# Hybrid SSD and expert layer: x transposed unscaled, one more place for early weight chunks, and the last expert pair loaded by halves

**Profiler page.** How to read it: one execution, slowest core, us unless ns; L and a number is a source line. 1 busy time by engine, 2 the same in 40 slices (tenths; PEclk the granted TensorE clock), 3 DMA queues, 4 the chain that set the end, 5 groups by cost and what they waited for, 6 DMA issues and landing times.

```text
span 1147.1 us, 13589 instructions
## 1 busy us (share of the span) xinstructions
PE 1063.0 (93%) x5480; PEld 533.0 (46%) x5480; DVE 352.5 (31%) x556; ACT 200.8 (18%) x290; POOL 56.6 (5%) x63
## 2 busy tenths in 40 slices
PE   7999999899999899989898989889998989898986
PEld 7999987543434243434343434343434333334332
DVE  5988886331212121212121212121212121212111
ACT  4646455200001010101000000000000000000001
POOL 1001047000000000000000000000000000000000
PEclk9999999899999999999999999999999999999998
DMA  9675589899999999999999999999999999999994
GB/s 275 232 228 168 183 310 396 302 359 385 427 428 427 429 429 429 427 428 427 429 429 430 429 429 427 428 427 429 429 430 429 429 427 428 427 429 429 428 413 152
DMA packets 60065, 441.50 MB, mean 385 GB/s; under 512 B 6528, under 2 KB 29180, under 8 KB 35132
## 3 DMA queue, kind: packets, MB, share of 16 engines
q1 hardware_dynamic: 57980, 436.87, 92.6%
q0 software_dynamic: 464, 3.69, 0.8%
q10 hardware_dynamic: 1584, 0.43, 0.2%
HBM read 439.90 MB, written 1.06 MB: 384 GB/s over the span
## 4 chain that ended last, share of the span: by engine, by line
PE 57%; DMA 34%; DVE 5%; issue 2%; SPq 1%; ACT 1%; POOL 0%; DVEq 0%; ACTq 0%; POOLq 0%
PE ps L1743 35%; DMA ring<-in_w_gate_up 34%; PE ps L1728 6%; PE ps L1495 2%; PE ps L1489 2%; PE ps L1490 2%; PE ps L1821 2%; PE ps L1644 1%; PE ps L1645 1%; PE ps L1648 1%; DVE wlo L1010 1%; PE ps L1859 1%; PE ps L1815 1%; DVE work L1065 1%; PE ps L1439 1%
## 5 line engine op out<-in xcount | busy, mean ns | idle before, releaser
L1743 PE MATMUL ps<-ring,work 128*64 128x512 f32 x3040 | 690.2, 605 | 63.3 <-DMA ring<-in_w_gate_up 57.2
L1743 PEld LDWEIGHTS ps<-ring,work 128*64 128x64 f32 x3040 | 225.4, 139 | 501.6 <-issue 483.1
L1360 DVE TENSOR_SCALAR work<-ps 128x512 f32<-128x512 f32 x32 | 22.1, 692 | 434.1 <-PE ps L1743 433.6
L927 ACT ACTIVATE work<-work 128x512 f32<-128x512 f32 x32 | 20.2, 630 | 532.9 <-DVE work L1360 531.4
L1385 DVE TENSOR_TENSOR work<-work,ps 128x512 f32<-128x512 f32 x60 | 41.3, 688 | 223.5 <-PE ps L1859 223.5
L1489 PE MATMUL ps<-xg,whi 128*128 128x256 f32 x336 | 83.2, 285 | 0.0
L1490 PE MATMUL ps<-xg,whi 128*128 128x256 f32 x336 | 82.4, 283 | 0.0
L1728 PEld LDWEIGHTS ps<-work 128*128 128x128 f32 x512 | 63.8, 199 | 14.6 <-issue 14.6
L1728 PE MATMUL ps<-work 128*128 128x128 f32 x512 | 68.4, 287 | 0.7 <-DVE work L1306 0.7
L763 ACT ACTIVATE whi<-work 128x1024 fp32r<-128x1024 f32 x58 | 58.2, 1051 | 52.3 <-PE ps L1495 40.2
L1489 PEld LDWEIGHTS ps<-xg,whi 128*128 128x128 f32 x336 | 64.5, 192 | 0.5 <-issue 0.5
(11 more groups left out here) (232 smaller groups left out, 629.2 us busy)
## 6 DMA issues: line engine op xcount, KB each, us to landing
ring<-in_w_gate_up SPq DMA_DIRECT2D x123, 2048.0 KB, 26.8
ring<-in_w_down SPq DMA_DIRECT2D x59, 2048.0 KB, 26.8
work<-in_w_in SPq DMA_DIRECT2D x22, 1024.0 KB, 5.6
work<-in_w_out SPq DMA_DIRECT2D x8, 1024.0 KB, 5.0
ring<-in_w_down SPq DMA_DIRECT2D x8, 1024.0 KB, 7.9
ring<-in_w_gate_up SPq DMA_DIRECT2D x6, 1024.0 KB, 26.0
ring<-acum_scratch POOLq DMA_DIRECT2D x1, 2048.0 KB, 10.4
work<-in_w_gate_up SPq DMA_DIRECT2D x1, 2048.0 KB, 17.3
```

The source lines that it names most:

```text
L1360: sent(dve.tensor_scalar(gate[:, n * 512:n * 512 + 512], ps[:, n, :], LIMIT, None, ALU.min), gate_ready, i * 2 + (n + 1))
L1743: mm = pe.matmul(ps[a * 64:a * 64 + 64, bank, :], lhs[:, a * 64:a * 64 + 64], w[a], start=first, stop=last, skip_group_check=True)
```

**Old kernel.**

| what | us |
|---|---|
| median of 3 runs | 1147.55 (1146.79 to 1147.62) |
| the profiled execution's own time | 1148.83 |
| its span | 1147.1 |
| TensorE matmul busy | 1063.0 (93%) |
| VectorE / ScalarE busy | 352.5 (31%) / 200.8 (18%) |
| moved by DMA | 441.50 MB, mean 385 GB/s |
| chain that ended last: TensorE / DMA / VectorE | 57% / 34% / 5% |

**Reference program.**

```python
xn = rms_norm(h, norm1_w)
h = h + mixer_block(xn, w_in, ...)          # projections, state-space scan, short conv, w_out
xn = rms_norm(h, norm2_w)
logits = xn @ w_router + b_router           # top 4 of 32, gates = softmax of the four
# for every expert e, with the tokens that chose it:
gu = xb @ w_gate_up[e] + b_gate_up[e]       # 1024 -> 2 x 1024
gate, up = minimum(gu[:, :1024], 7), clip(gu[:, 1024:], -7, 7)
hid = (up + 1) * (gate * sigmoid(1.702 * gate))
out = hid @ w_down[e] + b_down[e]           # 1024 -> 1024
h = h + (out * g)                           # at the rows of those tokens
return rms_norm(h, final_norm_w)

def rms_norm(x, w):
    return x * rsqrt(mean(x * x, -1) + 1e-5) * w
```

**Patch.** It has three parts. x is transposed as soon as it is loaded, without the scale; a product of ones with the two diagonals spreads the row scales over all partitions (`rms_ps`), ScalarE copies them to SBUF, and VectorE multiplies each of the eight tiles by the scales and by `norm1_w` while it copies it. The place `chunk0` takes chunks 0, 9 and 18, and what lay there (`xsel[1]`, `final_row`, two of `squares`) lies elsewhere; chunks 9 to 12 are loaded by halves, and chunk c up to 26 waits for chunk c - 9, later ones for c - 8. In the last pair the third gate and up step, and the first down step, are loaded as two halves for both experts, and the last down step in another cut; the products follow that order.

```diff
-        HALVED = (9, 10, 11)
+        REUSED = 9
+        AGAIN = 18
+        HALVED = (9, 10, 11, 12)
+        def first_slot(c):
+            return max(c - 1, 0)
+        def second_slot(c):
+            return (c - 2) % RING
+        def ring_slot(c):
+            return (c - 3) % RING
...
-                    sp.wait_ge(upper_done, 2)
-                    load_halved(9, 0)
-                    sp.wait_ge(chunk_done, 2)
-                    load_halved(9, 1)
-                    sp.wait_ge(upper_done, 4)
-                    load_halved(10, 0)
-                    load_halved(11, 0)
-                    sp.wait_ge(chunk_done, 3)
-                    load_halved(10, 1)
-                    sp.wait_ge(chunk_done, 4)
-                    load_halved(11, 1)
-                    for c in range(12, RING + 1 + 2 * CHUNKS):
-                        if c == EARLY + RING:
-                            continue
+                    for c in (9, 11):
+                        for half, done_ in ((0, upper_done), (1, chunk_done)):
+                            sp.wait_ge(done_, c - 8)
+                            load_halved(c, half)
+                            sp.wait_ge(done_, c - 7)
+                            load_halved(c + 1, half)
+                    for c in (13, *range(15, 27)):
+                        sp.wait_ge(chunk_done, c - 8)
+                        load_chunk(0, c, first=True)
+                    for c in range(27, RING + 3 + 2 * CHUNKS):
                         sp.wait_ge(chunk_done, c - RING + 1)
                         load_chunk(0, c)
...
+                def load_rows(first_c, first_sem):
+                    for half in range(2):
+                        for c in range(first_c, first_c + 2):
+                            slot = ring_slot(c)
+                            sp.wait_ge(chunk_done, done + (t * 2 * CHUNKS + c - RING + 1))
+                            e, step = PAIRS * 2 - 2 + c % 2, c % CHUNKS // 2
+                            cols = slice(half * 2048, half * 2048 + 2048)
+                            src = w_gate_up[e, 512:768, :] if step < 4 else w_down[e, 0:512, :]
+                            sp.dma_start(ring[:, slot, cols], src.rearrange("(p k) n -> p (k n)", p=P)[:, cols])\
+                                .then_inc(ring_full[slot] if half else first_sem, 16)
+                load_rows(2 * CHUNKS - 8, last_rows)
...
-                for c in range(2 * CHUNKS - 4, 2 * CHUNKS - 2):
-                    sp.wait_ge(chunk_done, done + (t * 2 * CHUNKS + c - RING + 1))
-                    load_chunk(t * 2, c)
-                for part_, (rows_, cols) in enumerate(((slice(0, 4), slice(0, 512)), (slice(0, 2), slice(512, 1024)),
+                load_rows(2 * CHUNKS - 4, last_down)
+                for part_, (rows_, cols) in enumerate(((slice(0, 2), slice(0, 1024)), (slice(2, 4), slice(0, 512)),
                                                        (slice(2, 4), slice(512, 1024)))):
...
+            act.wait_ge(rms_ps, 1)
+            act.activation(gcs[:, 0:T], ps[:, 1, 0:T], ACT.Copy).then_inc(rms_taken, 1)
...
-            act.wait_ge(chan_ready, 1)
-            for k in range(KD - 2, KD):
-                act.wait_ge(xT_ps, k // 2 + 1)
-                act.activation(xnT[:, k, :], ps[:, 4 + k // 2, (k % 2) * T:(k % 2) * T + T], ACT.Copy,
-                               scale=chan[:, R_N1 + k:R_N1 + k + 1]).then_inc(xT_act, 1)
...
+            dve.wait_ge(rms_taken, 1)
             def take_xT(b):
                 dve.wait_ge(xT_ps, b + 1)
-                dve.tensor_tensor(xnT[:, 2 * b:2 * b + 2, :], ps[:, 4 + b, :].rearrange("p (k t) -> p k t", k=2),
-                                  spread(chan[:, R_N1 + 2 * b:R_N1 + 2 * b + 2], 2, T), ALU.mult)\
-                    .then_inc(xT_dve, 1)
+                for k in (2 * b, 2 * b + 1):
+                    ins = dve.scalar_tensor_tensor(out=xnT[:, k, :], in0=ps[:, 4 + b, (k % 2) * T:(k % 2) * T + T],
+                                                   scalar=chan[:, R_N1 + k:R_N1 + k + 1], in1=gcs[:, 0:T],
+                                                   op0=ALU.mult, op1=ALU.mult)
+                ins.then_inc(xT_dve, 1)
...
-                if n == 2:
-                    take_xT(2)
-                    dve.wait_ge(xT_dve, 3)
+                if n >= 2:
+                    take_xT(n)
+                dve.wait_ge(xT_dve, n + 1)
...
-            spin(3, 1)
+            spin(2, 1)
+            for t in range(TT):
+                pe.wait_ge(x_loaded[t], 16)
+                for k in range(KD):
+                    mm = pe.transpose(ps[:, 4 + k // 2, (k % 2) * T + t * P:(k % 2) * T + t * P + P],
+                                      h[:, t, k * P:k * P + P], ident[:, :])
+                    if t and k % 2:
+                        mm.then_inc(xT_ps, 1)
...
                 pe.wait_ge(diag_ready, t + 1)
-                for k in range(KD):
-                    mm = pe.matmul(ps[:, 4 + k // 2, (k % 2) * T + t * P:(k % 2) * T + t * P + P],
-                                   h[:, t, k * P:k * P + P], diag[:, t, :], start=True, stop=True)
-                    if t and k % 2:
-                        mm.then_inc(xT_ps, 1)
+                mm = pe.matmul(ps[:, 1, t * P:t * P + P], ones[:, :], diag[:, t, :], start=True, stop=True)
+            mm.then_inc(rms_ps, 1)
...
-                    by_part = step == 1 and last_of is not None
+                    by_part = last_of is not None
...
+                    for n, kk in ([(n, r + kk) for r in (0, 2) for n in range(2) for kk in range(2)] if by_part else
+                                  [(n, kk) for n in range(2) for kk in range(4)]):
```

More of the change, by code:

```diff
@@ L241, in hybrid_layer @@
         wr = work[:, 17408:17664].rearrange("p (k n) -> p k n", k=KD)
-        xsel = [work[:, c:c + 1024].rearrange("p (k j) -> p k j", k=KD) for c in (0, 12288)]
+        xsel = [work[:, c:c + 1024].rearrange("p (k j) -> p k j", k=KD) for c in (0, 6144)]
         gate = work[:, 1024:2048]
@@ L250, in hybrid_layer @@
         weighted = (work[:, 0:1024], hid)
-        squares = (gate[:, 0:512], gate[:, 512:1024], work[:, 12288:12800], work[:, 12800:13312])
-        final_row = work[:, 6144:7168]
+        squares = (gate[:, 0:512], gate[:, 512:1024], work[:, 13312:13824], work[:, 13824:14336])
+        final_row = work[:, 12288:13312]
         sel = work[:, 7168:7424].rearrange("p (t j) -> p t j", t=TT)
@@ L287, in hybrid_layer @@
         chunk0_full = sem("chunk0_full")
+        last_rows = sem("last_rows")
         last_upper = sem("last_upper")
@@ L290, in hybrid_layer @@
         last_middle = sem("last_middle")
+        last_down = sem("last_down")
         ring_full = [sem(f"ring_full{s}") for s in range(RING)]
@@ L294, in hybrid_layer @@
         upper_done = sem("upper_done")
-        upper_full = [sem(f"upper_full{c}") for c in range(3)]
+        upper_full = [sem(f"upper_full{c}") for c in range(4)]
         out_stored = sem("out_stored")
@@ L302, in hybrid_layer @@
         diag_ready = sem("diag_ready")
+        rms_ps = sem("rms_ps")
+        rms_taken = sem("rms_taken")
         hi_pool = sem("hi_pool")
@@ L310, in hybrid_layer @@
         xT_dve = sem("xT_dve")
-        xT_act = sem("xT_act")
         dt_ps = sem("dt_ps")
@@ L500, in load_halved @@
             def load_halved(c, half):
[L502 to L505, removed]
+                slot = second_slot(c)
+                dst, full = (chunk0, chunk0_full) if c == REUSED else (ring[:, slot, :], ring_full[slot])
+                e, cols = c // CHUNKS * 2 + c % 2, slice(half * 2048, half * 2048 + 2048)
+                sp.dma_start(dst[:, cols], chunk_rows(e, c % CHUNKS // 2)[:, cols])\
+                    .then_inc(full if half else upper_full[c - HALVED[0]], 16)
             def load_chunk(pair, c, first=False):
@@ L513, in load_chunk @@
                 step = c % CHUNKS // 2
-                slot = (c - 1) % RING
+                slot = (first_slot if c < REUSED else second_slot if c < AGAIN else ring_slot)(c) if first else ring_slot(c)
                 dst, full = ring[:, slot, :], ring_full[slot]
-                if first and c == 0:
+                if first and c in (0, AGAIN):
                     dst, full = chunk0, chunk0_full
@@ L522, in load_pass @@
                 if not first:
-                    for c in range(RING + 1):
+                    for c in range(RING + 3):
                         sp.wait_ge(chunk_done, done + (c - RING + 1))
@@ L544, in load_pass @@
                 with sp.Fori(1 if first else 0, PAIRS // 2 - 1) as t:
-                    for c in range(RING + 1, RING + 1 + 2 * CHUNKS):
+                    for c in range(RING + 3, RING + 3 + 2 * CHUNKS):
                         sp.wait_ge(chunk_done, done + t * (2 * CHUNKS) + (c - RING + 1))
@@ L548, in load_pass @@
                 t = PAIRS // 2 - 1
-                for c in range(RING + 1, 2 * CHUNKS - 6):
+                for c in range(RING + 3, 2 * CHUNKS - 8):
```

(82 more changed lines are left out.)

**After the run.** Run time stayed within half a per cent, down by 0.43%.

The changed kernel takes 1141.86 us (median of 5 runs, 1140.9 to 1143.91) against 1147.55 us (1146.71 to 1149.05), a ratio of 0.9957 with a 95% interval of 0.9943 to 0.9970. It is 5.7 us faster; 7.5 were forecast, and the time lies in the range.

The account below looks back on a forecast made before the run. From about 270 us on the weight stream, at 429 GB/s, was taken to bound the kernel. 1147.55 - 4.9 - 3.2 + 0.5 = 1140.0 us, range 1136.5 to 1144.0.

Parts of the forecast that it names:

- first term: Entry to the experts: one more 2.1 MB chunk fits the hole where the weight stream waits for places; 4.9 us gained.
- the later waits stay where they are: Experts' entry, after the filled hole: later waits do not move, since every later chunk is then one further on.
- second term: Last pair of experts: loads by halves in product order move the end from 1134.4 to about 1131 us; 3.2 us gained.
- a lowered clock: Strongest way to no gain: stream waits from chunk 27, last products start on a lowered clock; with head's loss, 1148.0 us.
- the last quarter follows the stream's last bytes: End of the last pair: only the last quarter's 8 products, 1.9 us, come after the stream's last bytes near 1126.7 us.
- third term: Head: VectorE scales eight tiles, 3.6 us, instead of three pairs at 0.67 us, starting earlier but ending later; 0.5 us lost.

**Why the prediction was right in its total and wrong in two of its places.**

**The main cause of the faster time** is the ninth place for weight chunks, kept until the weight stream is never short of places again, at chunk 26. With the change whole but chunks 13 and 15 to 26 waiting as with eight places, the time was 1147.36 us against 1141.86: the 5.5 us that this takes away are nearly all of the gain over 1147.55. The change lets the stream move 366 GB/s instead of 331 over the 56 us from 214 us on, 1.96 MB more. From 270 to 1040 us it runs at 428 GB/s in both kernels, so those 4.6 us stay won to the end. The Trainium skill's page "DMA: Bandwidth & Descriptors", section "Where 436 GB/s comes from", puts the ceiling of the ports at 435 GB/s; the trace agrees, with 428 in the long middle of the kernel. The same section of the Trainium skill says that for transfers between HBM and SBUF the HBM side binds, at about 358 GB/s; these loads from HBM ran at 428, and the measurement decides.

**The size of the first term held, its place did not.** The prediction credited 4.9 us because one more chunk fits into the hole in the stream at 220 to 232 us. The hole is indeed filled, from 206 GB/s to 381. But with chunks 9 to 11 loaded at the old points, and 12 right behind them, the hole came back (227 GB/s) and the time was 1142.84 us, only 1.0 more: the stream caught up at 241 to 250 us, 434 GB/s against the change's 291. And with the hole filled but only eight places for the later chunks, the stream stood at 35 GB/s at 258 to 264 us and all of the gain was lost. The step that failed is that filling the hole is what wins the chunk. What wins it is how far ahead the loads may be at the last wait, whichever of the earlier holes takes the bytes. That the later waits stay where they are held in sum, because the change keeps the place for those chunks: from 241 to 270 us the stream moved 346 GB/s before and 340 after.

**The second term was nearly the right size, 3.2 us forecast and 3.55 measured, and mostly from another source; that is luck.** Its own parts did not add up to it either: last bytes at 1126.7, 2 us for landing and 1.9 us of products end at 1130.6 us, which is 3.8 us before 1134.4. The prediction had the last pair's third gate and up step start a half earlier. It does, but with that step loaded whole the time was 1142.1 us against 1141.86. The fourth step's weights come no earlier for it: TensorE waits 2.74 us for them, and the next 32 products take 8.86 us instead of 7.09. Without any of the end's new loads the gate and up products end at 1108.92 us, in the change at 1108.94. What counts, by elimination, is the first down step's halves. Without any of the end's new loads the time was 1145.41 us; the down products then start 2.17 us later, and 64 of them take 16.54 us at a granted clock of 0.50 in their first stretch, where the change takes 14.47 us at 1.00. The prediction named a lowered clock only as a danger of the change. In the traces it is what the old end pays: the 64 down products take 15.46 and 16.54 us in the two kernels with the old end, and two times 7.09 to 7.13 us in all six with the first down step in halves. That the last quarter follows the stream's last bytes did not hold either: the last 32 products start when their first part has landed, at 1120.21 us, and run through 7.13 us.

**The third term has the right sign and no firm size.** 0.5 us was charged to the new head. With the old head put back the kernel took 1140.62 us, 1.2 less, and the intervals overlap. In the trace the new head starts its copies 1.9 us earlier, VectorE needs 0.43 us for each of eight tiles, and the next piece of its work, the first weight split, starts at 18.10 us instead of 17.96. Against the kernel before, the first products start 1.55 us earlier, but 3.78 us of idle time on TensorE lies ahead of them, and 16 take 3.78 us instead of 2.16; the prediction did not have this. With the old head put back they started at 13.44 us in its trace, before the change's 13.90.

**A cost that the prediction left out.** The load of `final_norm_w` (512 KB) moved from 241.59 us, where the stream has gaps, to 299.95 us, where it runs at 428 GB/s without one. At that rate 0.52 MB take 1.2 us from the weights; this is an estimate, as no run put the load back alone. It is already in the 4.6 us above: of the weights 2.48 MB more move by 270 us, 5.8 us at 428 GB/s, near the 5.5 that the late waits take away.

**What is left open.** Undone one at a time, the three parts give 5.5, 3.55 and -1.2 us, 7.8 in all, and the whole change gives 5.7. The 1.2 us of the moved load are a loss that none of these runs undoes, which leaves 6.6. Late waits with the new end gained nothing over the kernel before. In its trace the end's gain is there, as the down products end at the same time as before's (1134.38 us against 1134.42) although the stream moves its last bytes some 2.4 us later (estimated from 241 GB/s at 1128 to 1130 us against 178 at 1126 to 1128). The moved load, 1.2 us, and the chunks issued 1.4 us later behind a later head account for that. What remains is within what the head's start and the runs vary by, and was not separated.

**What to carry to other kernels.**

A stream that waits for buffers is not sped up by filling the hole that one sees first: count how many loads may be ahead at the last wait before it runs free, and keep the extra buffer until then. At the end of a stream, split the load that the idle engine waits for last; an earlier start in front of another wait was worth nothing here. A product group that follows a wait is priced from rows behind such a wait, not from the steady ones. When a buffer takes the place of other data, look where that data's own load goes.

**What the runs showed of the hardware.**

TensorE's clock can fall after short waits in an otherwise busy stretch. Behind the 2.10 us wait of the last pair with its old loads it was granted 0.50 from 1115 to 1120 us, the lower of its two levels, 1.2 of 2.4 GHz, and 64 products took 16.54 us; where the change runs on without that wait it was 1.00. It does not always fall: in the same execution 64 gate and up products behind a wait of 2.76 us took 13.95 us with 1.00 granted, and in the kernel before 15.65 us behind a wait as long, with 0.81 and 0.84 granted in the first two stretches of 5 us. In the changed head, after 3.78 us idle:

```profile
13.00:18.00 5.00, 4.10 (x20) 3.69 (x24) 3.47 (x7) 2.72 (x4) 0.00 (x0) 0.50 0.98 320
```

The Trainium skill's page "TensorE: Matmul & The Clock Gate", section "Part 1: The HAM clock gate", says that an idle array is clocked at 1.2 GHz and a busy one at 2.4; the trace agrees, with 16 products in 3.78 us behind the gap where the old head's take 2.16.

The old head's own transposes vary with no difference in code. The 32 products took 6.17 us in the kernel before and 4.31 us in the changed kernel with the old head, and the work behind them ended 2.0 us apart. These are the rows of the two, in that order:

```profile
7.78 6.17 PE L1439 MATMUL ps<-ring,work 128*128 128x128 f32 x32
```

```profile
7.48 4.31 PE L1465 MATMUL ps<-ring,work 128*128 128x128 f32 x32
```

Each product's weight load took 333 ns in the first and 192 ns in the second (medians). The granted clock of both first 13 us reads 1.00, so the rows do not say why.
